# A two-layer fp32 model kernel: high halves first in the first fills, the residual copied into the banks of the last sum, rotations' additions put behind splits, one gate half split later

**Profiler page.** How to read it: one execution, slowest core, us unless ns; L and a number is a source line. 1 busy time by engine, 2 the same in 40 slices (tenths; PEclk the granted TensorE clock), 3 DMA queues, 4 the chain that set the end, 5 groups by cost and what they waited for, 6 DMA issues and landing times.

```text
span 892.3 us, 13312 instructions
## 1 busy us (share of the span) xinstructions
PE 826.3 (93%) x5239; PEld 654.6 (73%) x5239; DVE 507.0 (57%) x787; ACT 369.8 (41%) x520; POOL 90.6 (10%) x114
## 2 busy tenths in 40 slices
PE   4999999999999987876698899999999999999997
PEld 4999789788888633322332699877777899999995
DVE  5989577864563411100110676465676786777765
ACT  5333453465333311001011665456544654554642
POOL 4232000121000000000000201212170100000000
PEclk9999999999999999977899999999999999999999
DMA  9655556225889999999999996534636755645311
GB/s 296 220 191 201 189 198 228 94 95 189 315 312 371 368 422 423 421 423 421 422 421 405 336 200 204 187 111 175 170 114 230 265 178 190 198 159 190 121 48 47
DMA packets 95433, 217.46 MB, mean 244 GB/s; under 512 B 14047, under 2 KB 44893, under 8 KB 83609
## 3 DMA queue, kind: packets, MB, share of 16 engines
q1 hardware_dynamic: 94697, 215.06, 67.2%
q10 hardware_dynamic: 576, 1.44, 0.4%
q0 software_dynamic: 112, 0.30, 0.1%
HBM read 215.44 MB, written 1.34 MB: 243 GB/s over the span
## 4 chain that ended last, share of the span: by engine, by line
PE 70%; DMA 12%; DVE 10%; ACT 3%; issue 2%; SPq 2%; POOL 0%; DVEq 0%; POOLq 0%; ACTq 0%
PE ps L967 15%; PE ps L969 15%; PE ps L968 15%; DMA moe_ring<-in_w_expert_in 10%; PE ps L1507 7%; PE ps L1378 5%; DVE w_lo L1931 3%; SPq L834 1%; PE ps L1478 1%; DMA up_odd_d<-in_w_expert_out 1%; PE ps L1343 1%; PE ps L1408 1%; PE ps L1402 1%; PE ps L1180 1%; DVE mreg L1987 1%
## 5 line engine op out<-in xcount | busy, mean ns | idle before, releaser
L1931 DVE TENSOR_TENSOR w_lo<-stage,w_hi 128x2048 fp32r<-128x2048 f32 (+1 forms) x44 | 102.1, 2357 | 26.8 <-ACT w_hi L1595 24.9
L1595 ACT ACTIVATE w_hi<-stage 128x2048 fp32r<-128x2048 f32 (+1 forms) x44 | 79.4, 1851 | 50.7 <-PE ps L969 45.6
L968 PE MATMUL ps<-w_lo,x_hi 128*128 128x512 f32 (+1 forms) x232 | 89.1, 384 | 0.0
L969 PE MATMUL ps<-x_hi,w_lo 128*128 128x256 f32 x280 | 79.9, 285 | 0.0
L967 PE MATMUL ps<-x_hi,w_hi 128*128 128x256 f32 x232 | 67.0, 289 | 4.4 <-DVE w_lo L1931 3.7
L968 PE MATMUL ps<-x_lo,w_hi 128*128 128x256 f32 x232 | 66.3, 286 | 0.0
L967 PE MATMUL ps<-w_hi,x_hi 128*128 128x512 f32 x152 | 61.7, 406 | 0.0
L969 PE MATMUL ps<-w_hi,x_lo 128*128 128x512 f32 x152 | 59.6, 392 | 0.0
L1378 PE MATMUL ps<-moe_ring,qk 128*32 128x512 f32 x304 | 48.3, 687 | 11.5 <-DMA moe_ring<-in_w_expert_in 11.3
L969 PEld LDWEIGHTS ps<-x_hi,w_lo 128*128 128x128 f32 x280 | 54.4, 194 | 0.0
L968 PEld LDWEIGHTS ps<-w_lo,x_hi 128*128 128x128 f32 x232 | 44.0, 190 | 8.0
(11 more groups left out here) (424 smaller groups left out, 2158.4 us busy)
## 6 DMA issues: line engine op xcount, KB each, us to landing
stage<-in_w_in SPq DMA_DIRECT2D x22, 2048.0 KB, 8.2
moe_ring<-in_w_expert_in SPq DMA_DIRECT2D x38, 1024.0 KB, 17.8
moe_ring<-in_w_expert_out SPq DMA_DIRECT2D x16, 1024.0 KB, 17.4
stage_b<-in_w_up SPq DMA_DIRECT2D x12, 1024.0 KB, 6.8
stage<-in_w_down SPq DMA_DIRECT2D x11, 1024.0 KB, 5.0
stage<-in_w_up SPq DMA_DIRECT2D x10, 1024.0 KB, 7.5
up_odd<-in_w_expert_in SPq DMA_DIRECT2D x8, 1024.0 KB, 18.1
down_odd_a<-in_w_expert_out SPq DMA_DIRECT2D x6, 1024.0 KB, 23.9
```

The lines of the kernel that those rows point to most:

```text
L968: mm(out, still[0], moving[1], start=False, stop=False)
L969: return mm(out, still[1], moving[0], start=False, stop=last)
L1595: act(split_pair(n)[0][:, cols], staged(n)[:, cols], ACT.Copy).then_inc(hi_ready, 1)
L1931: tt(lo[:, cols], staged(n)[:, cols], hi[:, cols].bitcast(fp32), ALU.subtract).then_inc(lo_ready, 1)
```

**Starting point.**

- time, median of 3 runs (range): 894.08 us (892.45 to 894.18)
- profiled execution: 894.03 us
- its span, mean granted TensorE clock: 892.3 us, 0.978
- TensorE, VectorE, ScalarE, GpSimd busy: 826.3, 507.0, 369.8, 90.6 us
- chain that ended last: TensorE 70%, DMA 12%, VectorE 10%, ScalarE 3%

**Task.**

```python
def first_block(x, positions, ...):
    xn = rms_norm(h, norm1_g[l])
    proj = xn @ w_in[l]
    q, k, v, qi, ki, wi, su, sv, ga, gb = split_columns(proj)
    q = rope(q.reshape(B, L, N_HEADS, HEAD_DIM), positions)
    k = rope(k.reshape(B, L, N_HEADS, HEAD_DIM), positions)
...
    qi = rope(qi.reshape(B, L, IDX_HEADS, IDX_DIM), positions)
    ki = rope(ki[:, :, None, :], positions)[:, :, 0]
    y_attn = dsa_attention(q, k, v, qi, ki, wi)
    y_sgu = spatial_gating(jax.nn.gelu(su), jax.nn.gelu(sv), sgu_norm_g[l], sgu_w[l], sgu_b[l])
    merged = (jax.nn.sigmoid(ga) * (y_sgu @ w_branch_a[l])
              + jax.nn.sigmoid(gb) * (y_attn @ w_branch_b[l]))
    h = h + merged @ w_out[l]
    h = h + hier_moe(rms_norm(h, norm2_g[l]), ...)

def hybrid_layer(x, ln1, w_in, ...):
...
    x = x + merged @ w_o
    h2 = rmsnorm(x, ln2)
    u = causal_dwconv(h2 @ w_up, conv_w, conv_b)
    a, b = jnp.split(u, 2, axis=-1)
    return x + (jax.nn.silu(a) * b) @ w_down
```

**Modification.** The fills of the index keys, and the first fill of each unit of index queries, queries and keys, run the products that need only the high part of the weights first, over all 8 slices, and the products with the low part behind them. The addition that ends a rotation waits on GpSimd for the split of a later unit. The router's weights are scaled on GpSimd rather than VectorE, and three small copies out of PSUM go to ScalarE. One half of a gate unit's split, and two of the four splits of the gating product's tiles, come later in the order. In the second layer the output projection, the transposed features and the final sum have other banks, and ScalarE copies the residual into the sum's banks, in place of TensorE's identity product.

```diff
@@ -290,7 +290,7 @@
     next(s for s in steps if (s.get("kind"), s.get("i")) == ("qk", 1))["beside_exp"] = early["unit"]
     steps.insert(first_head, early)
-    split_behind("ga", 1, 1, ("mix", 1))
+    split_behind("ga", 1, 1, ("mix", 3))
     split_behind("pc", 0, 0, ("pab", 3))
@@ -506,7 +506,6 @@
         consts_ready = sem("consts_ready")
         vec_ready = sem("vec_ready")
-        relrow_ready = sem("relrow_ready")
         squares, pow_ready, xs_ready, norm_tr = sem("squares"), sem("pow_ready"), sem("xs_ready"), sem("norm_tr")
@@ -568,8 +567,20 @@
                     eng.wait_ge((pj_free if op == "pj" else at_free)[b], (n - b) // 4 + 1)
+        def at_bank(kind, i):
+            if kind in ("ft", "frow"):
+                return 2 + i % 2
+            return 4 + where[kind, i] % 4
+        def last_sum(t, hf):
+            return at_bank("mt", 2 * hf + t)
         def norm_bank(i, b):
+            if i == 0:
+                return (1, 2, 3, 5)[b]
             at = next(n for n, s in enumerate(steps) if s["op"] == "norm" and s["i"] == i)
@@ -1000,6 +1011,39 @@
                 return last
+            def keys_by_features(bank, w):
+                for half in range(2):
+                    coming.pop(0)
+                for k in range(KT):
+                    if k % (KT // 2) == 0:
+                        wait_split(eng, 0, k // (KT // 2))
+                    eng.wait_ge(xf_act, k + 1)
+                    mm(ps[:, bank, 0:S], w[0][:, k, 0:P], x_hi[:, k, :], start=k == 0, stop=False)
+                    mm(ps[:, bank, 0:S], w[1][:, k, 0:P], x_hi[:, k, :], start=False, stop=False)
+                for k in range(KT):
+                    eng.wait_ge(xf_dve, k + 1)
+                    last = mm(ps[:, bank, 0:S], w[0][:, k, 0:P], x_lo[:, k, :], start=False, stop=k == KT - 1)
+                return last
+            def high_parts_first(bank, unit, w):
+                for half in range(2):
+                    coming.pop(0)
+                    eng.wait_ge(hi_ready, hi_count(unit, half))
+                    for m in range(2):
+                        for k in range(half * KT // 2, (half + 1) * KT // 2):
+                            for x in (x_hi, x_lo):
+                                mm(ps[:, bank, m * S:(m + 1) * S], w[0][:, k, m * P:(m + 1) * P], x[:, k, :],
+                                   start=(m, k) == (0, 0) and x is x_hi, stop=False, skip_group_check=True)
+                for half in range(2):
+                    wait_split(eng, unit, half)
+                    for m in range(2):
+                        for k in range(half * KT // 2, (half + 1) * KT // 2):
+                            last = mm(ps[:, bank, m * S:(m + 1) * S], w[1][:, k, m * P:(m + 1) * P], x_hi[:, k, :],
+                                      start=False, stop=k == KT - 1, skip_group_check=True)
+                return last
             first_tile = 0
@@ -1022,12 +1066,17 @@
                         coming.append((k, lambda k=k: wait_read(eng, "at", "xn", k // 2)))
                 coming.sort(key=lambda c: c[0])
-                if (kind, i) != ("wo", 3):
+                if kind == "wo2":
+                    bank = last_sum(i % 2, i // 2)
+                    wait_read(eng, "at", "mt", i)
+                elif (kind, i) != ("wo", 3):
                     pj_wait_free(eng, n)
...
                     w = parts(split_pair(s["unit"]), {"pab": D, "pc": D}.get(kind, WIDTH.get(kind, UNIT)))
                 if kind == "kiwi":
-                    last = by_features(bank, 0, w, 0)
+                    last = keys_by_features(bank, w)
+                elif kind in ("qi", "q", "k") and s["first"]:
+                    last = high_parts_first(bank, s["unit"], w)
                 elif kind in ("qi", "q", "k", "su", "qc"):
@@ -1102,8 +1151,12 @@
             def fill_at(s):
                 n, kind, i = s["n"], s["kind"], s["i"]
-                bank = 4 + n % 4
+                bank = at_bank(kind, i)
                 at_wait_free(eng, n)
+                if (kind, i) in (("ft", 2), ("ft", 3), ("frow", 0)):
+                    wait_read(eng, "at", "ft", 2 if kind == "frow" else i - 2)
+                elif kind == "ft":
+                    wait_read(eng, "pj", "pc", i + 1)
                 if kind == "vec":
@@ -1300,16 +1353,6 @@
                     gather_of(half, 1).then_inc((gather_a, gather_b)[half], 1)
-            def residual_into_psum(t):
-                for b in (2 * t, 2 * t + 1):
-                    fills = sum(1 for s in steps[:steps.index(cur)] if s["op"] == "at" and s["n"] % 4 == b)
-                    eng.wait_ge(at_free[b], fills)
-                eng.wait_ge(h_ready, 7 + t)
-                for hf in range(2):
-                    mm(ps[:, 4 + 2 * t + hf, :], ident[:, :], h_tok[:, t, hf * BANK:(hf + 1) * BANK],
-                       start=True, stop=False, skip_group_check=True)
             def norm(i):
@@ -1327,7 +1370,7 @@
                         if t == NT - 1 and k % 2 == 1:
                             last.then_inc(norm_tr, 1)
-                for k in range(KT):
+                for k in range(KT if i != 0 else 0):
@@ -1471,8 +1514,7 @@
                             bank, c0 = m // 2, m % 2 * S
                             if half == 0 and m % 2 == 0:
-                                fills = sum(1 for s in steps if s["op"] == "pj" and s["n"] % 4 == bank)
-                                eng.wait_ge(pj_free[bank], fills)
+                                wait_read(eng, "pj", "pc", (3, 0)[bank])
                             for k in range(half * KT // 2, (half + 1) * KT // 2):
@@ -1504,7 +1546,7 @@
                         moving = [x[:, c:c + BANK] for x in pair]
                         for b, f in ((0, 0), (0, 1), (1, 0)):
-                            last = mm(ps[:, 4 + 2 * t + hf, :], still[b], moving[f], start=False, stop=False,
+                            last = mm(ps[:, last_sum(t, hf), :], still[b], moving[f], start=False, stop=False,
                                       skip_group_check=True)
@@ -1512,9 +1554,8 @@
                 first_up()
-                for t in range(NT):
-                    residual_into_psum(t)
-                wait_read(eng, "pj", "wo2", 3)
+                wait_read(eng, "at", "frow", 0)
+                eng.wait_ge(residual_in, 8)
                 with eng.Fori(0, (FFN_UNITS - 3) // 2) as i:
@@ -1646,9 +1687,19 @@
             def evac_at(s):
                 n, kind, i = s["n"], s["kind"], s["i"]
-                src = ps[:, 4 + n % 4, :]
+                src = ps[:, at_bank(kind, i), :]
                 free = at_free[n % 4]
-                if kind == "xt":
+                if kind == "wit":
+                    eng.wait_ge(at_full, n + 1)
+                    act(wi, src[:, 0:16].rearrange("p (t h) -> p t h", t=NT), ACT.Copy).then_inc(free, 1)
+                elif kind == "relbias":
+                    eng.wait_ge(at_full, n + 1)
+                    act(rel_row, src[0:12, 0:SKEW], ACT.Copy).then_inc(free, 1)
+                elif kind == "vec" and i > 0:
+                    eng.wait_ge(at_full, n + 1)
+                    c, f0, f1 = ((0, 8, 120), (120, 0, 88))[i - 1]
+                    act(vec[:, c + f0:c + f1], src[:, f0:f1], ACT.Copy).then_inc(free, 1)
+                elif kind == "xt":
                     half_square(i % 2, i // 2)
@@ -1812,6 +1863,10 @@
                 act(silu_cell, half_neg[:, 0:1], ACT.Silu)
+                eng.wait_ge(h_ready, 8)
+                for t in range(NT):
+                    for hf in range(2):
+                        act(ps[:, last_sum(t, hf), :], h_tok[:, t, hf * BANK:(hf + 1) * BANK], ACT.Copy).then_inc(residual_in, 1)
                 with eng.Fori(0, (FFN_UNITS - 3) // 2) as i:
@@ -1820,7 +1875,7 @@
                 for b in range(4):
                     eng.wait_ge(last_bank, b + 1)
-                    act(y_junk[:, b // 2, b % 2 * BANK:(b % 2 + 1) * BANK], ps[:, 4 + b, :], ACT.Square, scale=D ** -0.5,
+                    act(y_junk[:, b // 2, b % 2 * BANK:(b % 2 + 1) * BANK], ps[:, last_sum(b // 2, b % 2), :], ACT.Square, scale=D ** -0.5,
                         accum_out=ss_half[:, b:b + 1]).then_inc(last_squares, 1)
@@ -1902,7 +1957,7 @@
                 g0 = (C_G1, None, C_LN1, C_LN2)[i]
                 if i == 0:
-                    vectors(0)
+                    first_vector()
                     split(0, 0)
@@ -1960,12 +2015,11 @@
                 eng.sem_inc(ang_ready, 1)
-            def vectors(i):
-                c, f0, f1 = ((0, 0, 8), (0, 8, 120), (120, 0, 88))[i]
-                n = where["vec", i]
+            def first_vector():
+                n = where["vec", 0]
                 eng.wait_ge(at_full, n + 1)
-                step(eng.tensor_copy(vec[:, c + f0:c + f1], ps[:, 4 + n % 4, f0:f1]))
+                step(eng.tensor_copy(vec[:, 0:8], ps[:, 4 + n % 4, 0:8]))
                 eng.sem_inc(at_free[n % 4], 1)
@@ -2042,6 +2096,8 @@
```

(50 more changed lines are left out.)

**Effect.** Run time went down by 1.1%.

| | before | after |
|---|---|---|
| time, median (range), 4 runs each | 894.13 us (892.45 to 894.51) | 883.42 us (883.23 to 884.01) |
| profiled execution, its span | 894.03, 892.3 us | 883.23, 881.5 us |
| mean granted TensorE clock | 0.978 | 0.982 |
| TensorE, VectorE busy | 826.3, 507.0 us | 820.3, 500.7 us |

The ratio of after to before is 0.9893, 95% interval 0.9881 to 0.9905: 10.7 us faster.

What follows compares the result with a forecast made beforehand. VectorE's low halves and TensorE's products were taken to set the pace at the start, TensorE alone at the feed-forward stage. Gains of 3.0, 3.6 and 0.4 us summed to 7.0 us, giving 887 us, range 882.5 to 891.5.

Steps and rivals of the forecast that it cites:

- 3.0 us at the start: First weight fills, about 17 to 60 us: high halves first and a relieved VectorE win 3.0 us of idle and slow clock.
- 3.6 us from the residual: Feed-forward stage: copying the residual on ScalarE takes 3.6 us of matmuls off TensorE, all of it counted as gain.
- 0.4 us from the moved gate half and the banks: Moved half of a gate unit's split and reassigned banks: together 0.4 us won.
- The way to the other side that the forecast named: Waits for banks or ScalarE's copies eat 3.6 us, low clock costs 3.0 us, start wins nothing: 897 us; slower 0.06.

**Why the forecast held, and which of its terms were wrong.**

The change made the kernel 10.7 us faster (894.13 to 883.42 us). The forecast was 887 us with a range of 882.5 to 891.5, from three gains: 3.0 us at the start, 3.6 us from the residual, 0.4 us from the moved gate half and the banks. Direction and order of size were right, and the time fell inside the range; all three terms were mis-sized, the first by a factor of two, and the gain came out at 10.7 us where the sum said 7.0.

**The main cause is the first 82 us, with 5.9 of the 10.8 us between the two traces: TensorE no longer waits there for VectorE's low halves of the weights.** The forecast had 3.0 us: it counted 2.9 us of idle and 1.5 us of slow clock and took off a third, because VectorE would still need more time for a unit of weights than TensorE (11.9 and 12.6 us against 10.9) and the pause would come back later. Two things failed in this step. The count was short: TensorE's waits for low halves up to 82 us were 4.4 us in all (3.7 for weights and 0.7 for features), as pauses of 0.7 us ahead of 15 us, 0.27 us at 45 to 50 us and 0.45 us at 60 to 65 us were left out; with the 1.5 us of slow clock at 20 to 25 us, which both traces of before have and none of the changed kernels, and less the 0.3 us that the kernel after waits, they give 5.6 of the 5.9 us. And the third came off for nothing. VectorE's first two intervals are still 11.9 and 12.1 us after the change, yet no pause came of them, so they weren't the rate of the units behind them: they hold work that occurs once, 3.7 us of products behind the first split (21.7 to 25.6 us) and, behind the second, twice 1.4 us more of rotation products than later units have. From 41 us on, where the pauses had been, VectorE begins a unit every 9.3 us (41.23, 50.51), and TensorE needs 10.9. Before, the next unit came 13.1 us after that of 41.77 us: 1.1 us of it were what GpSimd's addition put on the split (5.63 us a pair against 4.49), and 2.7 us a burst of copies and router products from 47.4 us.

Two parts of the change make the 5.9 us, and each was undone alone. With the old order of products in the first fills the first products of the index scores start 3.1 us later and the kernel took 886.57 us. With VectorE's relief undone, that is the small copies and the router's products back on VectorE and GpSimd's additions no longer delayed, they start 2.8 us later and the kernel took 886.08 us. The sum is 5.9 us. High halves first let TensorE start sooner, since ScalarE has them ahead of VectorE's low halves (the index queries start at 17.3 instead of 19.6 us); relief keeps VectorE ahead of a TensorE that arrives sooner. The forecast named both and gave no share to either.

**Within the relief most hangs on the delayed additions.** With only the delay taken out the kernel took 885.67 us and the first products of the index scores started 2.1 us later. That leaves about 0.7 of the 2.8 us for the moved copies and router products, but the parting isn't clean: with the copies moved and no delay, a selection on GpSimd also fell into a split (6.53 us instead of 5.63), and the copies put back alone weren't measured. The Trainium skill's page "SBUF — State Buffer", section "Who interferes with whom", says that a VectorE instruction with two inputs in SBUF and a GpSimd instruction that reads SBUF exclude each other for the length of an instruction, and that which one waits follows from which was issued first. The traces agree: a pair of splits beside an addition of 1.29 us takes 1.14 us more, and without one it takes 4.49 us each time.

**The residual brought 2.8 us, not 3.6.** That TensorE was the limit there was right. The term was read from the busy time of the eight products (3.6 us), while what they occupy from start to start is 3.44 us. And 0.5 us was given back, because TensorE then reached the first down product ahead of VectorE's low half of the activations. With the products put back on TensorE the kernel took 886.2 us, the first down product (the first product of the final sum) started 2.8 us later, and that wait was gone. ScalarE's copies (2.14 us in all) cost nothing there.

**The gate half and the gating splits were worth 0.7 us, and 1.7 us beside them are the size of a clock's fall in the trace of before.** The forecast had 0.4 us for the gate half and the banks. Both traces of the kernel before show TensorE idle for 2.1 us in two parts at 171 to 174 us and a granted clock of 0.69 and 0.68 in the 5 us behind it, and the stage is 2.4 us shorter in the trace of after. With the late gate half and gating splits put back, the pause of 2.1 us returned with the clock at 1.00, and the stage grew by 0.7 us only, since the kernel after waits 1.3 us for GpSimd in the same stage. This kernel took 884.6 us. The kernel before itself spreads in two groups, on a second chip it had six times 890.8 to 891.1 us and once 892.7 us of span, and both its traces are of the longer kind (892.3 and 892.4 us). That the groups differ by this fall of the clock fits the size (1.7 us) but wasn't shown, as no execution of the shorter kind was traced, and the fall at 20 to 25 us (1.5 us) would fit as well. Against the shorter kind of before, the gain would be about 9 us. The Trainium skill's page "TensorE: Matmul & The Clock Gate", section "What's actually happening", says that the activity is looked at in windows that don't start with the kernel, so that the same kernel can run a different number of products at the low clock from run to run. This would fit the two kinds, and no run here shows it.

The way to the other side that the forecast named, new waits for the banks or for ScalarE's copies, didn't come: waits on shared banks are absent from TensorE's list, and all that is lost between the experts and the feed-forward stage is 0.4 us, a pause at 649 us for which the trace names no releaser. What the banks were worth by themselves wasn't measured.

**What to carry to other kernels.**

When two engines alternate as the limit, time between two starts on the second engine is not its rate: take out what occurs once and what another engine's overlapping instructions add before deciding that it will stop the gain. Where a product is made of a high and a low part that two engines make one after the other, run all that needs the first part ahead, and keep GpSimd's reads of SBUF out of VectorE's two-input instructions, since here the two gave 3.1 and 2.8 us and neither replaced the other. Price work taken off TensorE by the distance from start to start, and look which input of the next product would then arrive last.

**What the runs showed of the hardware.**

- The exclusion of VectorE and GpSimd costs either side. Two adjoining splits of 2.25 us held a GpSimd scaling that takes 0.60 us elsewhere until 4.65 us had passed, and an addition of 1.29 us that started 0.01 us ahead of a split lengthened the pair from 4.49 to 5.63 us.
- A pause of TensorE of 2.1 us in two parts was followed by a granted clock of 0.69 and 0.68 over 5 us in both traces of one kernel and by 1.00 in the one trace of another kernel with the same pause.
- Kernels whose code is the same from the experts on differed by 0.9 us at the first down product: in two traces ScalarE waited 2.7 us until a transfer of up weights had landed, and in three others 1.8 or 1.9 us for TensorE. Such a difference isn't to be put down to an edit made 500 us earlier.
- In the kernel with the old order of products, those of 14.3 to 17.4 us started 0.21 us apart, the spacing that the kernel before has at a granted clock of 0.50 to 0.57 (20 to 23 us), while the column shows 1.00. Near the start of a trace the spacing of equal products tells the clock better than the column.
